# Modulation products moved from the head of the kernel into the layers

**Trace summary.** How to read it: one execution, slowest core, us unless ns; L and a number is a source line. 1 busy time by engine, 2 the same in 40 slices (tenths; PEclk the granted TensorE clock), 3 DMA queues, 4 the chain that set the end, 5 groups by cost and what they waited for, 6 DMA issues and landing times.

```text
span 1728.9 us, 26020 instructions
## 1 busy us (share of the span) xinstructions
PE 1493.9 (86%) x11320; PEld 1429.8 (83%) x11320; DVE 600.8 (35%) x815; ACT 460.9 (27%) x646; POOL 397.8 (23%) x288
## 2 busy tenths in 40 slices
PE   5777794797999999998967784999999997999992
PEld 4555694697999999997967682999999997999992
DVE  6657598634102111014697623111110110010115
ACT  6767421433222122222313413111111110010114
POOL 1101571253344333443460512000000000000005
PEclk9999897899999999998988896999999998999995
DMA  9999230113423323233221017589788694649644
GB/s 319 327 307 348 70 98 27 47 55 122 126 74 90 118 74 98 59 101 98 74 73 49 6 55 288 180 272 333 257 287 299 237 325 134 215 146 304 228 146 166
DMA packets 249970, 286.64 MB, mean 166 GB/s; under 512 B 7470, under 2 KB 241600, under 8 KB 249815
## 3 DMA queue, kind: packets, MB, share of 16 engines
q1 hardware_dynamic: 244886, 272.17, 48.5%
q0 software_dynamic: 3760, 12.09, 1.9%
q10 hardware_dynamic: 1200, 0.56, 0.1%
HBM read 266.45 MB, written 19.07 MB: 165 GB/s over the span
## 4 chain that ended last, share of the span: by engine, by line
PE 71%; DVE 15%; DMA 5%; issue 3%; SPq 2%; ACT 2%; POOL 1%; POOLq 0%; DVEq 0%; ACTq 0%
PE PP L746 29%; PE PP L1014 22%; PE PP L1026 11%; DVE work L1500 7%; DMA mem<-in_w_ada 4%; PE PP L759 2%; PE PP L791 2%; DVE stat L1596 2%; PE PP L720 1%; PE PP L731 1%; PE PP L985 1%; PE PP L996 1%; DVE stat L1429 1%; DVE mem L1442 1%; DVE mem_r L1438 1%
## 5 line engine op out<-in xcount | busy, mean ns | idle before, releaser
L746 PE MATMUL PP<-hT_r,mem_r 128*128 128x260 f32 x2624 | 428.6, 284 | 4.6 <-DVE xT L1454 3.2
L1014 PE MATMUL PP<-big,mem 128*128 128x144 f32 (+2 forms) x2816 | 377.3, 297 | 15.6 <-issue 14.8
L1014 PEld LDWEIGHTS PP<-big,mem 128*128 128x128 f32 x2816 | 374.9, 192 | 16.7 <-issue 15.4
L604 POOL TENSOR_TENSOR mem_r<-mem,mem_r 128x1024 fp32r<-128x1024 f32 (+1 forms) x108 | 278.9, 2596 | 407.9 <-ACT mem_r L1142 407.2
L746 PEld LDWEIGHTS PP<-hT_r,mem_r 128*128 128x128 f32 x2624 | 362.5, 189 | 6.5 <-issue 2.5
L746 PE MATMUL PP<-mem_r 128*128 128x260 f32 x1312 | 263.8, 283 | 0.0
L746 PEld LDWEIGHTS PP<-mem_r 128*128 128x128 f32 x1312 | 201.7, 188 | 0.0
L1026 PE MATMUL PP<-big,mem 128*128 128x144 f32 (+2 forms) x1408 | 193.5, 294 | 0.0
L1026 PEld LDWEIGHTS PP<-big,mem 128*128 128x128 f32 x1408 | 186.6, 190 | 0.0
L1690 DVE TENSOR_TENSOR big<-PP,stat 128x256 f32<-128x256 f32 x88 | 37.4, 425 | 391.8 <-ACT stat L1325 391.8
L702 POOL DMA_INDIRECT mem<-y_by_expert,place x10 | 10.1, 1009 | 621.6 <-SPq L534 618.8
(11 more groups left out here) (236 smaller groups left out, 1097.0 us busy)
## 6 DMA issues: line engine op xcount, KB each, us to landing
mem<-in_w_moe SPq DMA_DIRECT2D x48, 1536.0 KB, 8.7
mem<-in_w_ada SPq DMA_DIRECT2D x48, 1024.0 KB, 11.0
mem<-in_w_moe SPq DMA_DIRECT2D x32, 1408.0 KB, 9.0
mem<-in_w_dense SPq DMA_DIRECT2D x20, 1024.0 KB, 5.4
mem<-in_w_in SPq DMA_DIRECT2D x16, 1024.0 KB, 5.4
mem<-in_w_moe SPq DMA_DIRECT2D x16, 1024.0 KB, 6.7
mem<-in_w_dense SPq DMA_DIRECT2D x16, 704.0 KB, 4.8
mem<-in_w_out SPq DMA_DIRECT2D x8, 1024.0 KB, 5.1
```

What stands on the lines that cost most here:

```text
L604: pool.tensor_tensor(r_(raw), raw, read_(hi), ALU.subtract).then_inc(w_lo, 1)
L746: mm = pe.matmul(PP[q][:, h, 0:HT], r_(w[:, k, :]), r_(x[:, k, HT * h:HT * h + HT]), start=(i == 0 and w is wh and x is hi), stop=(i == le ...
L1014: mm = pe.matmul(PP[w][:, f % 2, 0:n], raw[:, w, k, :], hn[:, k, 0:n], start=(k == 0), stop=(k == KD - 1))
```

**Timings so far.**

| | before |
|---|---|
| median of 3 runs | 1727.39 us (1726.95 to 1729.53) |
| profiled execution, its own time | 1730.72 us |
| profiled execution, its span | 1728.9 us |
| TensorE busy (matmul) | 1493.9 us, 86% |
| VectorE busy | 600.8 us, 35% |
| ScalarE busy | 460.9 us, 27% |
| GpSimd busy | 397.8 us, 23% |
| DMA moved | 286.64 MB, mean 166 GB/s |

**Computes.**

```python
mod = (silu(c) @ w_ada[l] + b_ada[l])[:, None, :]          # 9 x 6144, w_ada[l]: 1024 x 6144 fp32
shift1, scale1, gate1, shift2, scale2, gate2 = split(mod, 6)
h = rmsnorm(x, g_mix[l]) * (1 + scale1) + shift1
mix = token_mixers(h, ...)      # one projection to 2048 columns, short conv, spatial gating,
x = x + gate1 * mix             # 31-tap conv, pooling, group norms, output projection
h = rmsnorm(x, g_ffn[l]) * (1 + scale2) + shift2
f = swiglu(h, ...) if l == 0 else moe_swiglu(h, ...)       # dense, then top 2 of 8 experts
x = x + gate2 * f
```

**Patch.** The modulation is no longer computed as a stage of its own. For the first norm (scale1 and shift1 of layer 0) 8 chunks are loaded in four pairs and multiplied at the head. The other 10 sections of 1,024 columns are cut in 80 tiles of 128 columns, loaded by ScalarE's queue through a ring of three slots of 512 KiB, and multiplied at fixed places: 28 between the input projections (16 and 12), 8 + 8 at the group norms of the mixers, 4 at each of the three later norms, 20 between the first products of the dense layer, 4 in routing. All these products are plain fp32 (c stationary with 9 columns, weights moving); nothing is split. After 8 tiles a section is turned, and VectorE adds the bias and applies the norm's gain. x is loaded and turned ahead of the first modulation chunk.

```diff
-ADA_RING = 6
+ADA_RING = 3
+SECTIONS = [(0, GATE1), (0, SCALE2), (0, SHIFT2), (0, GATE2), (1, SCALE1), (1, SHIFT1), (1, GATE1), (1, SCALE2),
+            (1, SHIFT2), (1, GATE2)]
+FF_FILLS = [(0, 1), (0, 2), (0, 4), (0, 5), (0, 6), (0, 7), (0, 9), (0, 10), (1, 1), (1, 2)]
+for _key, _n in ([(("in", 0, q), 2) for q in range(3, 11)] + [(("mix", 0, 0), 4), (("mix", 0, 1), 2), (("mix", 0, 2), 2)]
+                 + [(("norm", 1), 4)] + [(("ff", h, f), 2) for h, f in FF_FILLS]
+                 + [(("norm", 2), 4)] + [(("in", 1, q), 2) for q in range(4, 10)]
+                 + [(("mix", 1, 0), 4), (("mix", 1, 1), 2), (("mix", 1, 2), 2)]
+                 + [(("norm", 3), 4), (("route", 0), 2), (("route", 1), 2)]):
+TURN = {("in", 0, 7): 0, ("in", 0, 11): 1, ("mix", 0): 2, ("ff", 0, 3): 3, ("ff", 0, 8): 4, ("ff", 1, 3): 5,
+        ("in", 1, 6): 6, ("in", 1, 10): 7, ("mix", 1): 8, ("route",): 9}
...
 # SyncE: x first, then the pairs, with vectors and mixer inputs between them
+            first_pair(0)
...
+            first_pair(1)
+            mixer_loads(0)
+            first_pair(2)
+            sp.wait_ge(ada_mm, 2)
+            first_pair(3)
+            load(WIN0, chunk(WIN0))
+            load(WIN0 + 1, chunk(WIN0 + 1))
+            sp.wait_ge(ada_mm, 4)
...
 # TensorE
-                        for k in range(KD):
-                            for lower, w in enumerate((ahi[:, j % 3], ada_slot(j))):
-                                mm = pe.matmul(PP[0][0:2 * NQ, j % 2, 0:256], r_(cs[:, k, :]), r_(w[:, k, :]),
-                                               start=(k == 0 and not lower), stop=(k == KD - 1 and bool(lower)))
+            def ada_fill(*key):
+                for g in FILL.get(key, ()):
+                    pe.wait_ge(ada_full[g % ADA_RING], 16 * (g // ADA_RING + 1))
+                    pe.wait_ge(*ada_row_after(g if key[0] == "route" else g - 1))
+                    for k in range(KD):
+                        mm = pe.matmul(ada_place(key, g), cs[:, k, :], adaw[:, g % ADA_RING, k, :], start=(k == 0), stop=(k == KD - 1))
+                    mm.then_inc(ada_mm, 1)
+            def first_chunk(i, c):
+                pe.wait_ge(ada_in[i], 32)
+                if i:
+                    pe.wait_ge(ada_row, 2 * i + c - 1)
+                for k in range(KD):
+                    mm = pe.matmul(PP[1][0:NQ, c, 256 * (i % 2):256 * (i % 2) + 256], cs[:, k, :], first_ada[i][c][:, k, :],
+                                   start=(k == 0), stop=(k == KD - 1))
+                mm.then_inc(ada_mm, 1)
...
                             else:
+                                ada_turn("ff", h, f)
+                                ada_fill("ff", h, f)
                                 for w in range(2):
...
 # ScalarE: load of the tile three further on, then the row copy
+            def ada_rows(key, tiles=None):
+                for g in FILL.get(key, ()) if tiles is None else tiles:
+                    act.wait_ge(ada_mm, FIRST + g + 1)
+                    ada_load(g + ADA_RING)
+                    if g % 8 == 0:
+                        act.wait_ge(*ada_tr_after(g // 8 - 1))
+                    b, m = g % 8 // 2, g % 2
+                    act.activation(modrow[32 * b:32 * b + NQ, m * P:(m + 1) * P], ada_place(key, g), ACT.Copy).then_inc(ada_row, 1)
...
 # VectorE: after a turn, bias and gain
+            def ada_section(*key):
+                gi = TURN[key]
+                l, sec = SECTIONS[gi]
+                dve.wait_ge(*ada_tr_after(gi))
+                for m in range(2):
+                    dst = mod[:, l, 8 * sec:8 * sec + 8, :].rearrange("p (b m) q -> p b m q", m=2)[:, :, m]
+                    last = with_bias(dst, l, 8 * sec + m, by_section(ada_turned(key, m)))
```

More of the change, by code:

```diff
@@ L30 @@
 SLOT = KD * 256
-ADA_RING = 6
-NA = 24 // ADA_RING
+ADA_RING = 3
 EXPERT_RING = 6
@@ L62 @@
 SHIFT1, SCALE1, GATE1, SHIFT2, SCALE2, GATE2 = range(6)
+SECTIONS = [(0, GATE1), (0, SCALE2), (0, SHIFT2), (0, GATE2), (1, SCALE1), (1, SHIFT1), (1, GATE1), (1, SCALE2),
+            (1, SHIFT2), (1, GATE2)]
+TILES = 8 * len(SECTIONS)
+FIRST = 8
+FF_FILLS = [(0, 1), (0, 2), (0, 4), (0, 5), (0, 6), (0, 7), (0, 9), (0, 10), (1, 1), (1, 2)]
+FILL = {}
+_at = 0
+for _key, _n in ([(("in", 0, q), 2) for q in range(3, 11)] + [(("mix", 0, 0), 4), (("mix", 0, 1), 2), (("mix", 0, 2), 2)]
[3 more added lines that the diff above has]
+                 + [(("norm", 3), 4), (("route", 0), 2), (("route", 1), 2)]):
+    FILL[_key] = range(_at, _at + _n)
+    _at += _n
+TURN = {("in", 0, 7): 0, ("in", 0, 11): 1, ("mix", 0): 2, ("ff", 0, 3): 3, ("ff", 0, 8): 4, ("ff", 1, 3): 5,
+        ("in", 1, 6): 6, ("in", 1, 10): 7, ("mix", 1): 8, ("route",): 9}
+SPAN = 3 * 32 + NQ
 WIN0 = 0
@@ L126, in trunk_program @@
         mod = sb("mod", [P, DEPTH, 48, NQ])
-        cs = sb_two("cs", [P, KD, 2 * NQ])
+        cs = sb("cs", [P, KD, NQ])
+        adaw = sb("adaw", [P, ADA_RING, KD, P])
         ident = sb("ident", [P, P])
@@ L220, in trunk_program @@
         outs = work
+        first_ada = [[cut(big, 5 * D + 4 * P + D + c * SLOT, KD, 256) for c in range(2)],
+                     [cut(mem, (2 + c) * SLOT, KD, 256) for c in range(2)],
+                     [cut(mem, (RING + c) * SLOT, KD, 256) for c in range(2)]]
+        first_ada.append(first_ada[0])
         lgT = stat2[0:NE]
@@ L251, in trunk_program @@
         w_hi, w_lo = sem("w_hi"), sem("w_lo")
-        ada_hi, ada_lo = sem("ada_hi"), sem("ada_lo")
+        ada_in = [sem(f"first_ada_in{i}") for i in range(4)]
+        ada_full = [sem(f"ada_slot_full{i}") for i in range(ADA_RING)]
         g_hi, g_lo = sem("g_hi"), sem("g_lo")
@@ L308, in slot, with ada_tile, ada_place, ada_turned @@
             return cut(mem, (n % RING) * SLOT, k, cols)
-        def ada_slot(j):
-            return cut(mem, (j % ADA_RING) * SLOT, KD, 256)
+        def ada_tile(g):
+            l, sec = SECTIONS[g // 8]
+            j = 8 * sec + g % 8
+            return w_ada_v[l][j // 2][:, :, P * (j % 2):P * (j % 2) + P]
+        def ada_place(key, g):
+            q, at = {"in": (2, 0), "mix": (1, HT), "norm": (3, HT if key[1] == 1 else 0), "ff": (2 * (key[-1] % 2) + 1, HT), "route": (1, 0)}[key[0]]
+            return PP[q][0:NQ, 1 if key[0] == "route" else g % 2, at:at + P]
+        def ada_turned(key, m):
+            if key[0] == "route":
+                return PP[1][:, 1, P + m * P:P + m * P + SPAN]
+            q, at = {"in": (3, 0), "mix": (1, HT + P), "ff": (2 * (key[-1] % 2) + 1, HT + P)}[key[0]]
+            return PP[q][:, m, at:at + SPAN]
+        def first_turned(i, m):
+            return PP[2][:, i % 2, HT + 48 * m:HT + 48 * m + 32 + NQ]
+        def by_section(ap):
+            n = (ap.ap[-1][1] + 31) // 32
+            return bass.AP(ap.tensor, ap.offset, list(ap.ap[:-1]) + [[32, n], [1, NQ]])
+        def ada_row_after(n):
+            return ada_row, FIRST + n
+        def ada_tr_after(gi):
+            return ada_tr, 4 + gi + 1
+        def ada_out_after(gi):
+            return ada_out, 4 + gi + 1
         def expert_slot(j, k, cols):
@@ L430, in mixer_loads, with first_pair @@
                 sp.dma_start(O["d_s"][l, :, 0:14, :], A["state_pool_d"][l, :, 1:15, :]).then_inc(stored, 16)
-            def ada_load(j, l, b):
-                sp.dma_start(ada_slot(j), w_ada_v[l][b]).then_inc(efull[j], 16)
+            def first_pair(i):
+                for c, b in enumerate((4 + i, i)):
+                    sp.dma_start(first_ada[i][c], w_ada_v[0][b]).then_inc(ada_in[i], 16)
             sp.dma_start(crow[0:1], A["c_prompt"]).then_inc(c_in, 16)
@@ L437, in _ @@
             sp.dma_start(rows[0:96, 2, :], A["b_ada"].rearrange("l (r p) -> (l r) p", p=P)).then_inc(b_in, 16)
[L438 to L464, removed]
-                    else:
-                        load(WIN0 + j, chunk(WIN0 + j))
@@ new lines, in _ @@
+            for t in range(4):
+                sp.dma_start(xin[:, t, :], A["x_prompt"][0, P * t:P * t + P, :]).then_inc(x_in, 16)
+            sp.dma_start(xin[0:NS, 4, :], A["x_sample"].rearrange("b s d -> (b s) d")).then_inc(x_in, 16)
+            first_pair(0)
+            for v in range(DEPTH):
+                for name, (at, n) in ROWS.items():
+                    src = A[name][v]
+                    if name in ("g_out", "conv_a_w", "conv_c_w"):
+                        src = src.rearrange("a (r p) -> (a r) p", p=P)
+                    else:
+                        src = src.rearrange("(r p) -> r p", p=P)
+                    sp.dma_start(rows[at:at + n, v, :], src).then_inc(vec_in, 16)
@@ L467, in _ @@
+            first_pair(1)
[6 more added lines that the diff above has]
+            sp.wait_ge(ada_mm, 4)
+            for j in (2, 3):
+                load(WIN0 + j, chunk(WIN0 + j))
             for n in range(WIN0, MOE - RING):
@@ L580, in _ @@
             pool.memset(bd, 0.0).then_inc(s["bd_zero"], 1)
[L583 to L597, removed]
             def lower(*units):
@@ L608, in norm_samples @@
```

(190 more changed lines are left out.)

101 lines of the change are left out of this document (10 added, 91 removed).

**After the run.** Run time went down by 3.0%.

The changed kernel takes 1676.12 us (median of 4 runs, 1672.52 to 1680.46) against 1727.17 us for the kernel before (4 runs): a ratio of 0.9703, 95% interval 0.9683 to 0.9723. Its profiled execution took 1675.75 us, with a span of 1674.0 us.

A forecast was written before the change was run, and what follows sets the result against it. The prediction took loading all modulation weights at the head as the limit. From 1727.4 us it subtracted 112 us gained there and added 64 us of tile costs, giving 1680 us, range 1655 to 1712.

The forecast's parts named there:

- the head was limited by loads: Head of the kernel: loading all modulation weights was said to be the limit, 331 GB/s for 160 us.
- The head was forecast to lose 112 us: Head: first product of layer 0 was to move from 194.5 us to near 82 us.
- that sum: Head after the change: first issue ending at 7.6 us, loads 32 us, eight chunks 28 us, then transposes, norm and split.
- The price of a tile: The other 80 tiles: 1.73 us each, 1.8 us with rests, 144 us of TensorE time.
- 20 tiles were to cost 38 us: Dense layer: TensorE busy 374 of 378 us, so its tiles add their full 36 us, with turns about 38.
- The rival: Small fp32 tiles cost double through waits and stall weight conversions: 144 us added, about 1760 us; chance of slower 0.07.
- Beside the convolutions: Convolution stretches: 16 tiles in layer 0 add about 9 us, 12 in layer 1 about 3, against 22 us idle each.
- The mixers' tiles: Mixer-output tiles: claimed to add some 8 us.
- routing 2: Routing: its tiles were claimed to add 2 us.
- The step that failed: Stages that receive the tiles: the 40 MB of later loads were claimed to find idle queues.
- the 4 to 5 us for the norms: Tiles at the later norms: claimed to add 4 to 5 us in all.
- 64 forecast: Sum of costs over dense layer, convolutions, mixers, norms and routing: claimed about 64 us.

**Why the prediction was right.**

The forecast was 1680 us and the kernel took 1676.12 us. The main cause of the gain is that 40 of 48 MiB of modulation weights, with their products, left the head of the kernel, where layer 0 had to wait for them: the first two input projections end at 89.1 us in place of 203.6, 114.6 us earlier. Neither half of that explains it by itself. With the loads alone cut to half in the kernel before, the head lost 24 us, because the conversions and products of three chunks, 7.6 us, then limited it where the loads had allowed 9.0; with the new fp32 products alone, still at the head, the kernel took 1755.29 us against 1728.93, since 48 chunks cost TensorE more than the loads cost the queues. Moving the products without the new form was not tried.

Step by step:

- That the head was limited by loads was right, but as a statement of this kernel's bound it was incomplete: the chain of conversion and product stood only 24 us behind, and for 19 us (80.5 to 99.7 us) no chunk was converted at all, while SyncE issued the loads of x and of small inputs and TensorE turned x and summed its channels.
- The head was forecast to lose 112 us, from a first product of layer 0 at 194.5 us to one near 82 us. From first product to first product it lost 112.9 us, but by luck: both ends were wrong by 6 us. 194.5 us is where the chain of waits enters these products; TensorE had begun them at 188.5 us. After the change they begin at 75.6 us, and the terms of that sum missed too: the last waited-for load landed at 45.2 us, not 40, as SyncE's issue of small loads held it back until 33.9 us; only two chunks' products, 9 us, stood behind it in place of eight with 28 us, the others running beside loads and norm; and transposes, norm and split took 21 us in place of 14.
- The price of a tile (eight fp32 products of 128 columns), 1.73 us by columns and 1.8 with rests, measured 1.795 us. It was taken from other fp32 products in the trace, per moving column, although their stationary operand was 128 wide and here it is 9. The Trainium skill, "FP8 and Floating Point Precision", section "TensorE Precision Notes", says that a true fp32 product takes four passes through the array. The trace is close to it: 224 ns for 128 columns is 1.75 ns a column, against 120 ns for 260 columns, 0.46 ns, in the rounded form, 3.8 times as much.
- In the dense layer TensorE was already full, so 20 tiles were to cost 38 us; they cost 38.5. With seven of eight products left out of these tiles, and every load and wait kept, 30.7 us came back. The rival, by which each tile would cost double through waits and stalled conversions, is refuted for these tiles by this.
- Beside the convolutions the idle time of TensorE was to swallow most: +9 and +3 us forecast, +9.8 and -0.8 measured. With the tile products there cut to one eighth, layer 0 lost 9.4 us and layer 1 nothing, although 44 us of work was gone; VectorE's taps, the multiply-adds of the convolution, then set the time as before.
- The mixers' tiles were to add 8 us and added 6.2, routing 2 and 2.3. No working stood behind these two terms.
- The step that failed: "The 40 MB of later loads find idle queues in these stages", and with it the 4 to 5 us for the norms. Two of the norms cost nothing. The last one cost 10.1 us: with three slots its fourth tile can be loaded only when its first is done, and that load took 10.96 us while six expert loads, 9 MiB, were under way; with the tile loads left out, 9.1 us of it vanished. How the 9.1 us split between the missing slot and the expert loads was not tried; a load of the median time, 5.0 us, would by my estimate have saved 6 of them. The queues were idle on average, and full at the one moment that counted.
- Not foreseen: the experts' stage took 6.5 us less, which offset the miss at the norm. It took the same 640.3 us in the kernel before with only its head's products changed, so no code near the experts is needed for it; what makes it stays open. As the profiled execution of the kernel before was 3.6 us above its median, part of it may be spread.

Costs of 66.1 us (64 forecast) against gains of 114.6 and 6.5 give the 54.9 us between the two profiles. That the costs agree so closely is partly luck: the norm's 5 to 6 us too much meet 2 us too little in the mixers and 4 in layer 1's convolution.

**What to carry to other kernels.**

A stage that is busy on several things at once must be judged by what stands second: halving the loads alone gave 24 us, while moving five sixths of loads and work together gave 114.6. A chain of waits can enter a group of products in its middle: read from the timeline when the first one starts (188.5 us, not 194.5). Work moved into other stages costs its full engine time where that engine is already full (20 tiles, 38.5 us) and nothing where another engine sets the pace (12 tiles, -0.8 us), so price each place by its own idle time. A load that is issued late needs an idle queue at that moment: look for what is issued just before it, not at the mean DMA share.

**What the runs showed that was not expected.**

The tiles keep TensorE's clock up. In the convolution stretch of layer 0 the granted clock was 0.87 of 2.4 GHz before (220 to 286 us) and 1.00 after. The sum over channels that follows the convolution came after 21.9 us of idle TensorE before and took 3.7 us; after the change it took 2.02 us, following 2.7 us of idle time; with the tile products cut to one eighth and 11.6 us of idle time it took 3.51 us again. The granted clock during the sum was 0.53, 1.00 and 0.57. Some of the added work thus pays itself back, 1.7 us in this place.

The taps of the two convolutions took 127.1 us of VectorE before and 110.3 us after: 30 of 120 took more than 1 us before, 21 after, the median staying at 0.74 us. GpSimd's weight conversions rose from a mean of 2596 to 2959 ns, but not their median (2398 and 2400 ns): two of 108 are recorded with 25.7 and 22.0 us, and while the first lasted, from 112.8 to 138.4 us, no tap took more than 1 us. With the tile products there cut to one eighth, no conversion lasted over 3.3 us and 29 taps were long again. So the two engines' long records go together; which of them holds the other was not tried.
